# Low parts of the weights: every second quarter moved to VectorE, GpSimd's in four pieces of 256 columns

## The chip, the core and the metric

One NeuronCore of one Trainium2 chip runs the kernel. The metric is the device time of one execution in microseconds (us), given as the median of several executions. Engines are named as in the profile: PE is TensorE, DVE VectorE, ACT ScalarE, POOL GpSimd, SP SyncE.

## What is computed

Three transformer-like layers on 256 tokens of width 1024, all in float32. Layer 0 projects the normed tokens (`h @ w_in`), runs a gated unit, differential attention over 8 heads and attention over 256 memory tokens, and adds `concat(...) @ w_out`. Layer 1 does the same with a convolution of 31 taps, three attentions per head (compressed, selected, window) and memory attention. The last block is a retention layer beside a gated linear recurrence, merged and projected, and then a feed-forward part:

```python
x = x + jnp.concatenate([y_a, y_b, y_m], axis=-1) @ w_out        # layers 0 and 1
...
x = x + mix @ w_out[l]                                           # last block
h = rms_norm_2(x, norm2_w[l])
up = h @ ffn_w_up[l]
gate, val = jnp.split(up, [D_FF], axis=-1)
gate = causal_depthwise_conv(gate, ffn_conv_w[l], ffn_conv_b[l])
x = x + (jax.nn.gelu(gate) * val) @ ffn_w_down[l]
```

The change touches none of this arithmetic. It concerns how every weight matrix is brought in.

## The kernel before

**Weights in two parts.** PE multiplies in a reduced float32 format (F32R). To keep float32 accuracy each weight `w` is split into `w_hi` (rounded) and `w_lo = w - w_hi`, the sources likewise, and `products` (L430 to L437) issues three matmuls for each product: hi by hi, hi by lo, lo by hi. Weights come in 126 **halves** (`HALVES`, L84), each a block of 2048 columns per partition, itself two **quarters** of 1024 columns. Quarter `q` belongs to half `q // 2`, so the odd quarter is the second one of its half. For each quarter:

- SP loads it into one of four slots of `raw` (L402 to L406). The load of quarter `q` waits until the low part of quarter `q - 4` is made, because that is the last reader of the slot.
- ACT copies it to `w_hi` (L868), one instruction of 128x1024. `w_hi` and `w_lo` have three slots of a half each, so half `j` waits until PE has finished half `j - 3`.
- POOL subtracts, `w_lo = raw - w_hi` (L1807), one instruction of 128x1024, as soon as the `w_hi` of that quarter is there.

PE's `begin(half)` waits for the low parts of both quarters (`wait_half`, L363).

**The order of the work** is written by hand for each engine, and each runs its list in order. PE's list sets the rest: it records for each result (`ring.after[name]`) how many halves it has begun by then. ACT calls `split_to(after + LEAD)` ahead of each wait for a result, with LEAD = 2, so that the two halves that follow are split before it waits. DVE has a `split_to` as well, which only keeps the count (L1171). POOL's list holds nothing but the low parts, 20 small powers for the norms (`rstd`, L1841) and the taps of one channel group of the convolution (L1818, L1820). Ahead of each norm it makes the low parts up to `norm_level`, the count that DVE had when it asked for the norm; otherwise it runs freely behind ACT.

**The stages**, with the times of the profile: memory and layer 0 projections 0 to 142 us (halves kv0, kv1, b_q, b_k, m_qg0, b_v; DVE norms and rotates q and k between them, `grouped_norm` L1232 to L1239 and `rope` L1250 to L1255), layer 0 attention 142 to 291 (20 units, with eight halves of projections as filler of PE), its output projection to 331, layer 1 projections 331 to 437 (d_q, dkv1, dkv2, cmp_w1, m_qg1), layer 1 attention and convolution 437 to 607, output to 665, the recurrence's projections and convolution 665 to 760, recurrence and retention 760 to 850, merging 850 to 985, feed-forward 985 to 1210 (36 halves, from `up_g0` on).

**What DVE does at a result.** `arrive` and `settle` in DVE's part call `split_to(ring.after[name] + LEAD)` and then wait for the result. `chunk_settled(name)` is `settle` for both halves of a block. A norm (`scale_from`, `grouped_norm`, `norm_rows`) waits for POOL's `rstd` and has no such call in it, and neither have the rotation and the scalar chain at L1600 to L1623.

Of the kernel before, what the change touches and what calls it, by code (L numbers as in the profile page):

```python
# [21 lines left out]
HALF = KT * HC  # L22
QUARTER = HALF // 2
RAW_SLOTS = 4
SPLIT_SLOTS = 3
# [185 lines left out]
def build(nc, early_d, late_d, positions_d, x_d, mem_d, blocks_d, out_d):  # L211
# [4 lines left out]
    with ExitStack() as ctx:  # L216
# [86 lines left out]
        w_hi_ready = sem("w_hi_ready")  # L303
        w_lo_ready = sem("w_lo_ready")
        SRC = ([f"{n}{j}" for n in ("mem", "x0_") for j in range(4)] + ["ym0", "ya0_0", "ya0_1", "yb0_0", "yb0_1"]
# [55 lines left out]
        stored = sem("stored")  # L361

        def wait_half(eng, half):  # L363
            eng.wait_ge(w_lo_ready, 2 * (half_index[half] + 1))

# [31 lines left out]
        @block_.sync  # L397
        def _(sp):
            sp.dma_start(rows[:, :, 0:D], mem_d.rearrange("(t p) d -> p t d", p=P)).then_inc(loaded["mem"], 16)
            sp.dma_start(early[:, :], early_d).then_inc(loaded["early"], 16)  # L400
            sp.dma_start(x[:, :, :], x_d.rearrange("(t p) d -> p t d", p=P)).then_inc(loaded["x"], 16)
            sp.dma_start(positions[:, :], positions_d).then_inc(loaded["positions"], 16)  # L402
            for q in range(2 * len(HALVES)):
                if q >= RAW_SLOTS:
                    sp.wait_ge(w_lo_ready, q - RAW_SLOTS + 1)
                sp.dma_start(raw[:, q % RAW_SLOTS, :], blocks_d[q]).then_inc(quarter_landed[q % RAW_SLOTS], 16)  # L406
            sp.wait_ge(out_ready, 1)
            sp.dma_start(out_d.rearrange("(t p) d -> p t d", p=P), h_rows[:, :, :]).then_inc(stored, 16)
            sp.wait_ge(stored, 16)
# [756 lines left out]
        def _(vec):  # L1166
            link = Chain(vec, vec_chain)
            V = nc.vector
            split = [0]

            def split_to(n):  # L1171

                split[0] = max(split[0], min(n, len(HALVES)))

            def arrive(ring, name):
# [621 lines left out]
        def _(pool):  # L1797
# [3 lines left out]
            def split_to(n):  # L1801

                while split[0] < min(n, len(HALVES)):
                    j = split[0]
                    for q in (2 * j, 2 * j + 1):
                        pool.wait_ge(w_hi_ready, q + 1)
                        nc.gpsimd.tensor_tensor(split_part(w_lo, q), raw[:, q % RAW_SLOTS, :],  # L1807
                                                split_part(w_hi, q).bitcast(F32), ALU.subtract).then_inc(w_lo_ready, 1)
                    split[0] += 1
# [158 lines left out]
```

## Time and profile before

| what | value |
|---|---|
| median of 3 runs | 1212.63 us (1211.46, 1212.63, 1213.42) |
| span of the profiled execution | 1210.2 us; from span to median 2.4 us lie around it |
| PE, DVE, ACT, POOL busy | 969.2, 632.4, 464.0, 703.9 us |
| low parts on POOL (L1807) | 252 instructions, 625.2 us |
| mean granted TensorE clock | 0.865 |
| HBM read | 137.32 MB, mean 114 GB/s |

The profiled execution's own device time is not given apart from the three runs; the span runs from its first to its last instruction. A stretch "331:437" is in us from the start of the span. A row of a timeline gives the start, the duration (several instructions in a row are merged, "x4"), the engine, the line, and in brackets the idle time before it and what ended it.

### The profile page before, as it was taken

To read this page: it belongs to the slowest core of one execution; us is meant where nothing else is said; L and a number is where in the kernel's file an instruction comes from. 1 tells how busy PE (TensorE), PEld (TensorE's weight loads), DVE (VectorE), ACT (ScalarE), POOL (GpSimd) and SP (SyncE) were. 2 spreads that over 40 slices of the span, in tenths; PEclk is the share of its full clock that TensorE was granted. 3 is DMA by queue.
4 is the path that set the end of the run, shared out by engine and by line. 5 is a ranking of instruction groups with operands and counts; after the bars stand their busy time and mean duration, and the time that the engine had idled before them with its cause. 6 is when DMAs were issued, how large, how long until landed. Compare 5 with 4: busy or idle time off the path is not lost.

```text
span 1210.2 us, 16805 instructions
## 1 busy us (share of the span) xinstructions
PE 969.2 (80%) x6760; PEld 913.5 (75%) x6760; DVE 632.4 (52%) x994; ACT 464.0 (38%) x754; POOL 703.9 (58%) x338
## 2 busy tenths in 40 slices
PE   3784777886788869767476997795999869999995
PEld 2784766776788858656466997795999869999994
DVE  3677656566238156888852997346012325333331
ACT  4532143442332225223133444634443334444441
POOL 5477433334466424555534768435967747988883
PEclk9997786988886679867677998898999879999998
DMA  7233322222334312211133445222645534655651
GB/s 266 86 122 105 105 70 70 71 70 70 105 92 137 103 53 75 66 35 35 35 103 118 144 136 175 71 103 87 192 157 161 155 110 149 193 183 183 180 187 51
DMA packets 37613, 139.45 MB, mean 115 GB/s; under 512 B 4256, under 2 KB 4256, under 8 KB 37280
## 3 DMA queue, kind: packets, MB, share of 16 engines
q1 hardware_dynamic: 37392, 136.97, 36.5%
q10 hardware_dynamic: 144, 1.41, 0.3%
q8 instruction: 53, 0.87, 0.3%
q14 instruction: 24, 0.20, 0.1%
HBM read 137.32 MB, written 1.05 MB: 114 GB/s over the span
## 4 chain that ended last, share of the span: by engine, by line
PE 46%; DVE 27%; issue 9%; POOL 9%; ACT 7%; DMA 1%; DVEq 0%; SPq 0%; ACTq 0%; POOLq 0%
PE psum L435 14%; PE psum L436 13%; PE psum L437 13%; POOL w_lo L1807 6%; DVE h_rows L1546 4%; POOL rstd L1841 3%; DVE logits L1368 2%; DVE h_rows L1641 2%; PE psum L486 2%; PE psum L541 2%; ACT logits L925 1%; DVE row_scale L1364 1%; ACT w_hi L868 1%; DVE rows L1239 1%; DVE rows L1236 1%
## 5 line engine op out<-in xcount | busy, mean ns | idle before, releaser
L1807 POOL TENSOR_TENSOR w_lo<-raw,w_hi 128x1024 fp32r<-128x1024 f32 x252 | 625.2, 2511 | 385.2 <-ACT w_hi L868 384.4
L868 ACT ACTIVATE w_hi<-raw 128x1024 fp32r<-128x1024 f32 x252 | 254.6, 1052 | 134.9 <-PE psum L437 95.0
L435 PE MATMUL psum<-h_hi,w_hi 128*128 128x256 f32 x768 | 223.2, 291 | 13.6 <-POOL w_lo L1807 9.5
L435 PE MATMUL psum<-w_hi,h_hi 128*128 128x256 f32 (+1 forms) x672 | 212.3, 316 | 19.1 <-POOL w_lo L1807 9.4
L436 PE MATMUL psum<-h_lo,w_hi 128*128 128x256 f32 x768 | 221.0, 288 | 0.0
L437 PE MATMUL psum<-h_hi,w_lo 128*128 128x256 f32 x768 | 220.8, 287 | 0.0
L436 PE MATMUL psum<-w_lo,h_hi 128*128 128x256 f32 (+1 forms) x672 | 205.6, 306 | 0.0
L437 PE MATMUL psum<-w_hi,h_lo 128*128 128x256 f32 (+1 forms) x672 | 205.0, 305 | 0.0
L435 PEld LDWEIGHTS psum<-w_hi,h_hi 128*128 128x128 f32 x672 | 145.9, 217 | 33.4 <-issue 22.6
L435 PEld LDWEIGHTS psum<-h_hi,w_hi 128*128 128x128 f32 x768 | 151.3, 197 | 18.6 <-issue 13.5
L436 PEld LDWEIGHTS psum<-h_lo,w_hi 128*128 128x128 f32 x768 | 151.5, 197 | 0.2
L437 PEld LDWEIGHTS psum<-h_hi,w_lo 128*128 128x128 f32 x768 | 151.2, 197 | 0.0
L436 PEld LDWEIGHTS psum<-w_lo,h_hi 128*128 128x128 f32 x672 | 146.5, 218 | 0.0
L437 PEld LDWEIGHTS psum<-w_hi,h_lo 128*128 128x128 f32 x672 | 145.6, 217 | 0.0
L435 PE MATMUL psum<-w_hi,y_hi 128*128 128x256 f32 (+2 forms) x416 | 133.2, 323 | 10.4 <-DVE y_lo L1211 4.6
L436 PE MATMUL psum<-w_lo,y_hi 128*128 128x256 f32 (+2 forms) x416 | 132.3, 321 | 0.0
L437 PE MATMUL psum<-w_hi,y_lo 128*128 128x256 f32 (+2 forms) x416 | 132.1, 320 | 0.0
L925 ACT ACTIVATE logits<-logits,neg_max 128x128 f32<-128x128 f32 (+2 forms) x96 | 41.4, 431 | 176.4 <-DVE neg_max L1355 113.2
L1841 POOL TENSOR_TENSOR rstd<-mean_sq,minus_half 128x2 f32<-128x2 f32 (+4 forms) x20 | 34.1, 1705 | 103.2 <-DVE mean_sq L1223 103.1
L435 PEld LDWEIGHTS psum<-w_hi,y_hi 128*128 128x128 f32 (+1 forms) x416 | 81.6, 197 | 15.2 <-DVE y_lo L1211 4.8
L486 PE MATMUL psum<-early,rows 128*128 128x128 f32 x116 | 25.8, 383 | 73.4 <-DVE rows L1255 28.4
L437 PEld LDWEIGHTS psum<-w_hi,y_lo 128*128 128x128 f32 (+1 forms) x416 | 81.7, 197 | 3.8
(255 smaller groups left out, 1396.5 us busy)
## 6 DMA issues: line engine op xcount, KB each, us to landing
raw<-in_blocks SPq DMA_DIRECT2D x252, 512.0 KB, 3.5
early<-in_early SPq DMA_DIRECT2D x1, 1647.0 KB, 8.5
attention<-in_late ACTq DMA_DIRECT2D x1, 1380.0 KB, 5.8
rows<-in_mem SPq DMA_DIRECT2D x1, 1024.0 KB, 5.1
x<-in_x SPq DMA_DIRECT2D x1, 1024.0 KB, 10.5
out_x<-h_rows SPq DMA_DIRECT2D x1, 1024.0 KB, 4.0
positions<-in_positions SPq DMA_DIRECT2D x1, 1.0 KB, 10.3
```

Of the source, the lines that this page charges most:

```text
L435: nc.tensor.matmul(out, lhs[0], rhs[0], start=start, stop=False, skip_group_check=shared_bank)
L436: nc.tensor.matmul(out, lhs[0], rhs[1], start=False, stop=False, skip_group_check=shared_bank)
L437: return nc.tensor.matmul(out, lhs[1], rhs[0], start=False, stop=stop, skip_group_check=shared_bank)
L486: mm = nc.tensor.transpose(bank[:, at:at + P], tiles(j, t), ident)
L541: mm = nc.tensor.matmul(psum[:, SCORE_BANK + score.slot(i), u.seg(t)], q[:, t * P:(t + 1) * P], k[:, 0:u.keys[t]], start=True, stop=True)
L868: nc.scalar.activation(split_part(w_hi, q), raw[:, q % RAW_SLOTS, :], ACT.Copy).then_inc(w_hi_ready, 1)
L925: ins = nc.scalar.activation(logits[:, i % 3, u.seg(t)], logits[:, i % 3, u.seg(t)], ACT.Exp, bias=neg_max[:, i % 2, t:t + 1], scale=-1.0, ...
L1368: ins = V.tensor_scalar(e, e, w[:, t:t + 1], None, ALU.mult)
L1546: ins = V.scalar_tensor_tensor(dst, src, w, dst, ALU.mult, ALU.add)
L1641: ins = V.scalar_tensor_tensor(xc(f)[:, lag:], tile_of(3072, f)[:, 0:S - lag], w, xc(f)[:, lag:], ALU.mult, ALU.add)
L1807: nc.gpsimd.tensor_tensor(split_part(w_lo, q), raw[:, q % RAW_SLOTS, :], split_part(w_hi, q).bitcast(F32), ALU.subtract).then_inc(w_lo_rea ...
L1841: rstd_ready.mark(nc.gpsimd.tensor_tensor(rstd[:, n % 2, 0:width], mean_sq[:, n % 2, 0:width], minus_half[:, 0:width], ALU.pow), name, pool)
```

## The change

DVE makes the low part of every odd quarter up to the feed-forward part, in one instruction of 128x1024. `SHARED` is twice the index of `("up_g0", 0)`, that is 180 quarters, of which 90 are odd. DVE makes them in its own `split_to`: when that is called with `n`, it makes those of the halves up to number `n - 2` (`lowered < split - 1`), one half less than ACT and POOL have with the same `n`. POOL skips those and cuts each of the 162 that it keeps (90 even ones and the 72 of the feed-forward part) into four instructions of 256 columns, the last of which raises the semaphore. The one semaphore for low parts becomes two, and PE and SP wait for the one that belongs to the quarter.

```diff
--- before.py
+++ after.py
@@ -21,6 +21,7 @@
 HC = CH // 2
 HALF = KT * HC
 QUARTER = HALF // 2
+LO_COLS = 256
 RAW_SLOTS = 4
 SPLIT_SLOTS = 3
 LEAD = 2
@@ -301,7 +302,7 @@
         loaded = {n: sem(f"{n}_loaded") for n in ("early", "mem", "x", "positions", "late")}
         quarter_landed = [sem(f"quarter_landed{i}") for i in range(RAW_SLOTS)]
         w_hi_ready = sem("w_hi_ready")
-        w_lo_ready = sem("w_lo_ready")
+        lo_by_pool, lo_by_vector = sem("lo_by_pool"), sem("lo_by_vector")
         SRC = ([f"{n}{j}" for n in ("mem", "x0_") for j in range(4)] + ["ym0", "ya0_0", "ya0_1", "yb0_0", "yb0_1"]
                + [f"x1_{j}" for j in range(4)] + ["cmp", "ym1", "yb1_0", "yb1_1", "ya1_0", "ya1_1"]
                + [f"x2_{j}" for j in range(4)] + ["xc", "lru_y"] + [f"ret_y{j}" for j in range(4)]
@@ -360,8 +361,21 @@
         vec_chain, act_chain, pool_chain = sem("vec_chain"), sem("act_chain"), sem("pool_chain")
         stored = sem("stored")
 
+        SHARED = 2 * half_index[("up_g0", 0)]
+
+        def of_vector(q):
+            return q < SHARED and q % 2 == 1
+
+        def lo_made(eng, q):
+            n = sum(of_vector(i) for i in range(q + 1))
+            if of_vector(q):
+                eng.wait_ge(lo_by_vector, n)
+            else:
+                eng.wait_ge(lo_by_pool, q + 1 - n)
+
         def wait_half(eng, half):
-            eng.wait_ge(w_lo_ready, 2 * (half_index[half] + 1))
+            for q in (2 * half_index[half], 2 * half_index[half] + 1):
+                lo_made(eng, q)
 
         def split_part(w, q):
 
@@ -402,7 +416,7 @@
             sp.dma_start(positions[:, :], positions_d).then_inc(loaded["positions"], 16)
             for q in range(2 * len(HALVES)):
                 if q >= RAW_SLOTS:
-                    sp.wait_ge(w_lo_ready, q - RAW_SLOTS + 1)
+                    lo_made(sp, q - RAW_SLOTS)
                 sp.dma_start(raw[:, q % RAW_SLOTS, :], blocks_d[q]).then_inc(quarter_landed[q % RAW_SLOTS], 16)
             sp.wait_ge(out_ready, 1)
             sp.dma_start(out_d.rearrange("(t p) d -> p t d", p=P), h_rows[:, :, :]).then_inc(stored, 16)
@@ -1166,11 +1180,18 @@
         def _(vec):
             link = Chain(vec, vec_chain)
             V = nc.vector
-            split = [0]
+            split, lowered = [0], [0]
 
             def split_to(n):
 
                 split[0] = max(split[0], min(n, len(HALVES)))
+                while lowered[0] < split[0] - 1:
+                    for q in (2 * lowered[0], 2 * lowered[0] + 1):
+                        if of_vector(q):
+                            vec.wait_ge(w_hi_ready, q + 1)
+                            V.tensor_tensor(split_part(w_lo, q), raw[:, q % RAW_SLOTS, :],
+                                            split_part(w_hi, q).bitcast(F32), ALU.subtract).then_inc(lo_by_vector, 1)
+                    lowered[0] += 1
 
             def arrive(ring, name):
                 split_to(ring.after[name] + LEAD)
@@ -1803,9 +1824,14 @@
                 while split[0] < min(n, len(HALVES)):
                     j = split[0]
                     for q in (2 * j, 2 * j + 1):
+                        if of_vector(q):
+                            continue
                         pool.wait_ge(w_hi_ready, q + 1)
-                        nc.gpsimd.tensor_tensor(split_part(w_lo, q), raw[:, q % RAW_SLOTS, :],
-                                                split_part(w_hi, q).bitcast(F32), ALU.subtract).then_inc(w_lo_ready, 1)
+                        lo, full, hi = split_part(w_lo, q), raw[:, q % RAW_SLOTS, :], split_part(w_hi, q)
+                        for c in range(0, QUARTER, LO_COLS):
+                            at = slice(c, c + LO_COLS)
+                            ins = nc.gpsimd.tensor_tensor(lo[:, at], full[:, at], hi[:, at].bitcast(F32), ALU.subtract)
+                        ins.then_inc(lo_by_pool, 1)
                     split[0] += 1
 
             link(nc.gpsimd.memset(minus_half[:, :], -0.5))
```

## Rows read from the trace of the kernel before

**Rows 1.** The page, part 4: shares of the chain that ended last
```profile
PE 46%; DVE 27%; issue 9%; POOL 9%; ACT 7%; DMA 1%; DVEq 0%; SPq 0%; ACTq 0%; POOLq 0%
```

**Rows 2.** Stretches: length, then busy us of PE, PEld, DVE, ACT, POOL
```profile
0.00:142.00 142.00, 87.34 (x636) 84.85 (x636) 91.03 (x98) 52.07 (x71) 89.67 (x40) 0.89 0.44 142
...
437.00:607.00 170.00, 124.94 (x732) 108.73 (x732) 136.64 (x289) 59.29 (x166) 82.22 (x77) 0.78 0.17 50
...
985.00:1210.00 225.00, 208.94 (x1453) 196.29 (x1452) 81.10 (x135) 91.41 (x105) 167.36 (x69) 0.96 0.50 155
```

**Rows 3.** GpSimd, groups by shape: busy us, mean ns, idle before
```profile
L1807 POOL TENSOR_TENSOR w_lo<-raw,w_hi 128x1024 fp32r<-128x1024 f32 x252 | 625.2, 2511 | 385.2 <-ACT w_hi L868 384.4
L1820 POOL TENSOR_TENSOR h_rows<-h_rows,rope_tmp 128x256 f32<-128x256 f32 x29 | 22.9, 790 | 2.3
L1818 POOL TENSOR_TENSOR rope_tmp<-rows,early 128x256 f32<-128x256 f32 x30 | 20.1, 670 | 2.0
```

**Rows 4.** VectorE, groups by shape: busy us, mean ns, idle before
```profile
L1718 DVE TENSOR_TENSOR scratch<-h_rows 128x1024 f32<-128x1024 f32 x2 | 2.5, 1225 | 0.1
```

**Rows 5.** Timeline of VectorE, 655:850 (start, us, instruction)
```profile
668.42 2.38 DVE L1619 TENSOR_SCALAR scratch<-scratch 128x8 f32<-128x8 f32 x1
...
673.18 0.17 DVE L1619 TENSOR_SCALAR scratch<-scratch 128x8 f32<-128x8 f32 x1
```

**Rows 6.** Timeline of ScalarE, 20:80 and 80:150: copies of finished halves
```profile
54.29 0.60 ACT L917 ACTIVATE attention<-psum 128x512 f32<-128x512 f32 x1 [3.12 <-PE psum L437]
...
88.25 0.60 ACT L917 ACTIVATE rows<-psum 128x512 f32<-128x512 f32 x1 [3.12 <-PE psum L437]
```

**Rows 7.** Timeline of VectorE, 20:80 and 80:150
```profile
57.51 4.96 DVE L1239 SCALAR_TENSOR_TENSOR attention<-attention,early 128x256 f32<-128x256 f32 x2
...
91.85 5.46 DVE L1239 SCALAR_TENSOR_TENSOR rows<-rows,early 128x512 f32<-128x512 f32 x2
...
102.20 0.69 DVE L1265 COPY q_t<-psum 128x512 f32<-128x512 f32 x1 [1.28 <-PE psum L486]
```

**Rows 8.** Timeline of ScalarE, 345:440: copies of dkv1, second half, and dkv2
```profile
354.77 0.60 ACT L917 ACTIVATE rows<-psum 128x512 f32<-128x512 f32 x1 [3.12 <-PE psum L437]
...
360.53 0.60 ACT L917 ACTIVATE rows<-psum 128x512 f32<-128x512 f32 x1 [3.12 <-PE psum L437]
...
385.25 0.21 ACT L917 ACTIVATE rows<-psum 128x48 f32<-128x48 f32 x1 [4.37 <-PE psum L437]
```

**Rows 9.** Timeline of VectorE, 345:440
```profile
359.02 5.51 DVE L1239 SCALAR_TENSOR_TENSOR rows<-rows,early 128x512 f32<-128x512 f32 x2
...
393.77 0.19 DVE L1485 TENSOR_SCALAR gates<-gates 128x48 f32<-128x48 f32 x1
```

**Rows 10.** Timeline of VectorE, 655:850, and of ScalarE there
```profile
690.92 17.96 DVE L1641 SCALAR_TENSOR_TENSOR h_rows<-rows,attention,h_rows 128x255 f32<-128x255 f32 x12
...
746.90 1.42 DVE L1265 COPY q_t<-psum 128x512 f32<-128x512 f32 x2
...
800.42 0.56 DVE L1677 TENSOR_TENSOR probs_t<-psum,attention 128x384 f32<-128x384 f32 x1 [24.20 <-PE psum L790]
...
844.63 1.41 DVE L1709 SCALAR_TENSOR_TENSOR rows<-act_tmp,psum 128x512 f32<-128x512 f32 x2
...
712.89 0.60 ACT L917 ACTIVATE rows<-psum 128x512 f32<-128x512 f32 x1 [3.12 <-PE psum L437]
```

**Rows 11.** Stretches again, GpSimd instructions that write w_lo alone
```profile
142.00:291.00 149.00, 43.74 (x19) 0.84 0.22 68
...
437.00:607.00 170.00, 37.96 (x16) 0.78 0.17 50
```

**Rows 12.** Feed-forward: ScalarE, GpSimd and VectorE timelines, 1000:1012
```profile
1003.02 2.01 ACT L868 ACTIVATE w_hi<-raw 128x1024 fp32r<-128x1024 f32 x2
...
1004.16 4.78 POOL L1807 TENSOR_TENSOR w_lo<-raw,w_hi 128x1024 fp32r<-128x1024 f32 x2 [8.04 <-ACT w_hi L868]
...
1010.89 0.69 DVE L1773 TENSOR_TENSOR rows<-psum,rows 128x512 f32<-128x512 f32 x1 [2.81 <-issue]
```

## Prediction

> **What bounds the kernel now.** The chain that ended last is 46% PE, 27% DVE and 9% POOL [rows 1]. By stretch it changes: in the feed-forward part PE is busy 209 of 225 us, in the first 142 us only 87, in layer 1's attention DVE is busy 137 of 170 us [rows 2]. POOL is never short of time over all: ahead of its low parts it sat idle for 385 us, waiting for ACT [rows 3]. What it costs is seen on DVE. The same instruction of 8 columns took 2.38 us while a low part ran and 0.17 us beside none [rows 5]: it waits for POOL's whole instruction, whose mean is 2.51 us [rows 3]. In the norm of q two multiplications of 512 columns took 5.46 us together [rows 7]; at the undisturbed rate of 1225 ns for 1024 columns [rows 4] they would take 1.3. The change aims at these waits.
>
> **What is added and removed.** 90 low parts leave POOL (90 x 2.51 = 226 us of its time) and come to DVE as 90 instructions of 128x1024; a subtraction-like one with two SBUF operands took 1225 ns [rows 4], so 110 us. It can't be hidden as such: DVE works through its list in order, and what stands behind the new instruction waits. It also waits for `w_hi`, but that is a half behind ACT and mostly there. POOL's 162 others become 648 pieces of 256 columns. The nearest rows are the convolution's taps, 670 and 790 ns with DVE against them [rows 3]; a quarter of 2.4 us plus a tenth for the start is 0.67, and neighbours overlap slightly, so I take 2.55 us for four, bounds 2.3 and 3.2 (4 x 790). A DVE instruction then waits at most about 0.65 us in place of 2.4.
>
> **The order is the main term.** PE may begin a half only when both quarters are low. POOL used to run freely ahead. DVE makes its quarter inside `split_to`, thus only where it next asks for a PE result, and one half later than the count says: when it asks for the last result of which PE had begun `n` halves, it makes the low part of half number `n` and no further. Before a norm, a rotation or the scalar chain it has therefore made the first half of the next block, never the second. PE then holds that second half until DVE is through the norm. Before, the second half ran beside the norm; now it runs after it. A hold costs a low part (1.25), the half itself (copies 354.77 and 360.53 are 5.76 apart [rows 8]) and about 1.5 us because the granted clock is at the lower of its two levels for some us after PE has idled (it is 0.89 over the first stretch [rows 2]): 8.5 us. Against it stands the relief of the norm.
>
> First stretch: kv1's second half was copied at 54.29, the norm of mk0 ended at 57.51 + 4.96 = 62.5 [rows 6, 7]; b_k's second was copied at 88.25, q was turned at 102.2 [rows 6, 7]. Both were free work and are now behind. The same holds for b_q, m_qg0 and b_v: five holds. Each norm loses most of its waits: q's two gain rows alone fall from 5.46 to some 2 us, and with the rest of the norm I credit 5 us each. 5 x (8.5 - 5) = **+17**, bounds +8 and +25.
>
> Layer 1: dkv1's second half is held by the norm of dq, but that norm is relieved by 6 (5.51 us for two multiplications [rows 9]) and PE had waited for it anyway: small. dkv2's second half, copied at 385.25 and thus begun at 379.5 [rows 8], must now wait for the norm of dk, which ended at 393.77 [rows 9]; shifted by +5 through the first hold and relieved by 9 it ends at 389.5, plus 1.25 is 390.8. That is 11.3 late, the compression's two halves stand behind it, and the clock adds 1: **+12**, bounds +6 and +18.
>
> Recurrence: PE had copied r_k by 712.89 while DVE was still in its convolution and reached the turned rows at 746.9 [rows 10]. The convolution shows what relief there is (12 instructions of 255 columns in 17.96 us [rows 10], for which some 5 us would do at the rate of rows 4): over scalars, convolution and rotation about 33 us. But x_lru0, x_lru1, r_q and r_k each wait with their second half (6.5 to 8 us each, 28 in all), and three halves of y_lru in a row follow the rotation, 17 us. 28 + 17 - 33 = **+12**, bounds 0 and +22. Retention: g_ret0's second half comes behind the scan and g_ret1's behind the group norm (DVE there until 844.63 [rows 10]). r_v0 starts late too, though DVE then had 24.2 us of idle time [rows 10] that covers most. 2 x 8.5 less 6.5 of gaps that PE had anyway: **+10.5**, bounds +3 and +16.
>
> Attention has no holds: DVE asks for a result in every unit, and a half lasts for two units and more, so that its low part is made ahead. DVE's waits are at most POOL's time there, 43.7 and 38.0 us [rows 11], and these halve. By the rows of single instructions I credit 9 and 17 us on the chain; the eight low parts at 1.5 us with their own wait take back 7 (PE shares the chain in layer 0) and 12: **-2** and **-5**. The two output projections hold half a piece each, **+3** with the relief of their norms; merging **+2** (DVE there reaches the result about when PE wants the half).
>
> Feed-forward: the chain is ACT's copy at 1003.02, two low parts from 1004.16 in 4.78 us, done at 1008.94; the half before it was read by DVE at 1010.89 [rows 12]. So 1.9 us are to spare for each half, and two quarters at +0.15 use 0.3: **0**, covered by PE's own 5.8 us. DVE takes none of these.
>
> Sum: 17 + 12 + 12 + 10.5 - 2 - 5 + 3 + 2 = +49.5. Against the span of 1210.2 that is 1259.7; with the 2.4 us that the median has above the span, **1262 us**.
>
> **Rivals.**
> 1. *The relief wins* (faster). If PE were not held, or the holds fell into time that it idled anyway, what is left is the relief: 25 us of norms in the first stretch, 10 in layer 1, some 10 in the recurrence (PE bound there), 7 in attention, less 7 for the rest: 1212.6 - 45 = 1168. It decides if a hold costs under 5 us rather than 8.5. For it speaks that every wait of rows 5 and 7 is real; against it that the halves in question were finished well before the norm ended [rows 6, 7], so that they can't be free now. 6%. The Trainium skill (GPSIMD Engine Reference, Performance versus the Vector engine) says that VectorE does elementwise work about twice as fast, and that using it stays the rule. By that rule alone this rival would come true; the rates in this trace agree with it (2.51 against 1.23 us), but it says nothing of where in a list the work stands.
> 2. *Holds half as dear.* The relief shortens the norms by more and the idle clock costs nothing: holds at 6.5 and relief at 6 in the first stretch, +6 in layer 1 and +5 for each of the last two: 1212.6 + 20 = 1233. 16%.
> 3. *GpSimd's pieces become the bound in the feed-forward part.* At 790 ns a piece [rows 3] a half costs POOL 6.3 us, while PE needs 5.8 (209 us busy [rows 2] for 36 halves). 36 x 0.5 = +18: 1280. It decides above 2.85 us a quarter. The in-place taps speak for it, the cheaper taps of 670 ns against. 12%. A sentence of the Trainium skill stands with it: the GPSIMD Engine Reference (Elementwise, side-by-side) puts software dispatch and a join of eight cores on each instruction, and 4497 ns on 2048 columns. An estimate from that page and the row of 1024 columns would be 0.3 us fixed for each piece, 3.3 us a quarter and, by the same sum, 1290 us; the taps of 670 ns in this trace speak against so large a fixed part.
> 4. *The held quarter starves the loads.* Its `raw` slot stays taken, SP stops, ACT stands at the next `w_hi` with its copies behind it. Were a copy (1.0 us [rows 12]) and half a us of load uncovered in each of ten holds, that is +15: 1277. 6%.
>
> **How the numbers follow.** The forecast has 60%. The range leaves out rival 1 and the tails: from 1228 (rival 2 and its lower bounds) to 1286 (rival 3). 0.2% is about what a measurement of this kernel can tell from no change. Faster by more than that: rival 1 and a corner of rival 2, 7%; within it, 2%; slower, 91%.
>
> **What would show it.** Right: PE's idle time before matmuls with `w_lo` is put down to DVE's subtraction, some 12 waits of 5 to 13 us, at kv1, b_q, b_k, m_qg0, b_v, dkv2, x_lru, r_q, r_k, y_lru, g_ret; the stretch up to attention ends near 159; L1364 and L1368 fall to near their undisturbed times; PE still has next to no idle time in the feed-forward part; POOL's pieces are near 0.65. Wrong: attention begins at 142 or before (no holds), pieces above 0.75 and PE idle in the feed-forward part (rival 3), or the attention stretches shrink by over 30 us together (relief larger than I take it).

## The result and the profile after

The changed kernel takes **1259.91 us** (median of 4 runs, 1259.43 to 1262.02) beside 1212.05 for the kernel before (4 runs, 1209.95 to 1213.42): a ratio of 1.0399, 95% interval 1.0385 to 1.0414. It is slower by 47.9 us. The span of the profiled execution went from 1210.2 to 1257.6 us.

The page of the changed kernel, part 4, the chain by engine and by line (answers to [rows 1]):

```profile
PE 40%; DVE 24%; POOL 15%; issue 12%; ACT 7%; DMA 1%; DVEq 0%; SPq 0%; ACTq 0%; POOLq 0%
POOL w_lo L1833 12%; PE psum L449 12%; PE psum L450 11%; PE psum L451 11%; DVE h_rows L1567 3%; POOL rstd L1867 2%; DVE w_lo L1192 2%; ACT logits L939 2%; PE psum L500 1%; PE psum L555 1%; DVE logits L1389 1%; DVE h_rows L1662 1%; DVE y_lo 
```

PE's share fell from 46% to 40% and POOL's rose from 9% to 15%. VectorE's own low part (L1192) has only 2%. The chain alone would send a reader to GpSimd. What holds PE is seen in another view, the waits of PE in the changed kernel (total us, times, longest):

```profile
PE psum L449 <- DVE w_lo L1192: 128.1, 18, 13.0
PE psum L565 <- DVE logits L1389: 53.8, 19, 7.9
...
PE psum L449 <- POOL w_lo L1833: 3.2, 4, 2.7
```

Eighteen times PE stood ahead of a half, 128.1 us in all, until VectorE had made its quarter; for GpSimd's quarters it waited 3.2 us. Ahead of all 18, VectorE had begun that low part within 0.04 us of the instruction before it in its list, so `w_hi` was there: what came late was VectorE's turn, not a load or a copy. The same view of the first 157 us and of 783 to 896, the retention:

```profile
PE psum L449 <- DVE w_lo L1192: 42.5, 5, 13.0
```

```profile
PE psum L449 <- DVE w_lo L1192: 29.3, 4, 9.1
```
The chain gives that time to what went on ahead of the low part. Of the wait that ends at 58.95 us it puts only the last 1.64 us on L1192, and behind the wait that ends at 100.48 it names GpSimd's `rstd` (5.44 us) and eight of its pieces (7.56). GpSimd's 12% are mostly the feed-forward part: from 1112 to 1228 us the chain is its low parts alone. In e6 below, where the quarters of that part are whole, the chain has

```profile
PE 51%; DVE 23%; issue 12%; ACT 7%; POOL 5%; DMA 1%; DVEq 0%; SPq 0%; ACTq 0%; POOLq 0%
```

Groups by shape of GpSimd, then of VectorE, after:

```profile
L1833 POOL TENSOR_TENSOR w_lo<-raw,w_hi 128x256 fp32r<-128x256 f32 x648 | 538.7, 867 | 466.2 <-ACT w_hi L882 465.1
```

```profile
L1192 DVE TENSOR_TENSOR w_lo<-raw,w_hi 128x1024 fp32r<-128x1024 f32 x90 | 128.0, 1437 | 58.8 <-ACT w_hi L882 50.0 <-ACT rows L931 6.8
```

GpSimd has 538.7 us of low parts where it had 625.2 [rows 3], for 162 quarters in place of 252. VectorE has 128.0 for its 90, 1437 ns each where 1225 was taken [rows 4]. The stretches that answer to [rows 2], their ends moved with the stages (us, then busy us of PE, PEld, DVE, ACT, POOL, granted clock, DMA share, GB/s):

```profile
0.00:157.00 157.00, 91.12 (x640) 88.49 (x640) 75.93 (x111) 52.20 (x71) 71.35 (x68) 0.85 0.35 128
452.00:622.00 170.00, 130.22 (x748) 113.14 (x748) 134.79 (x301) 59.88 (x167) 73.51 (x93) 0.76 0.15 50
1026.00:1257.00 231.00, 212.09 (x1456) 196.83 (x1455) 70.92 (x135) 92.35 (x105) 195.07 (x273) 0.95 0.50 151
```

Up to the start of attention (144.6 us before, 157.2 after) PE was busy 89.3 and 91.3 us: of the 12.6 us that this part grew, 10.6 are idle time.

**One hold, seen whole.** VectorE in the changed kernel, around the norm of mk0 (start, duration in us, instruction, idle time before it):

```profile
54.17 1.25 DVE L1257 TENSOR_TENSOR attention<-attention,rstd 128x512 f32<-128x512 f32 x1 [1.82 <-POOL rstd L1867]
55.45 1.69 DVE L1260 SCALAR_TENSOR_TENSOR attention<-attention,early 128x256 f32<-128x256 f32 x2
57.18 3.29 DVE L1192 TENSOR_TENSOR w_lo<-raw,w_hi 128x1024 fp32r<-128x1024 f32 x2
67.41 0.69 DVE L1253 TENSOR_TENSOR scratch<-attention 128x512 f32<-128x512 f32 x1 [6.94 <-ACT attention L931]
```

and PE there:

```profile
58.95 0.55 PE L449 MATMUL psum<-w_hi,y_hi 128*128 128x256 f32 x1 [9.41 <-DVE w_lo L1192]
```

The two gain rows take 1.69 us where they took 4.96 [rows 7], and the row ahead of them 1.25 where the kernel before has

```profile
54.61 2.87 DVE L1236 TENSOR_TENSOR attention<-attention,rstd 128x512 f32<-128x512 f32 x1 [1.82 <-POOL rstd L1841]
```

That is the relief, 4.9 us: the norm ends at 57.14 and not at 62.47, of which 0.4 is an earlier start. Behind it stands VectorE's low part; the first of the two at 57.18 ends some 1.6 us later, and only then, at 58.95, can PE begin kv1's second half, after 9.41 us of idling. VectorE then has nothing to do for 6.94 us, until that half's result has been copied. **The two engines, which ran side by side, take turns.** The recurrence shows it three times in a row (VectorE after, 696 to 737, rows with the idle time before them in brackets):

```profile
696.10 1.38 DVE L1659 TENSOR_SCALAR h_rows<-rows,attention 128x256 f32<-128x256 f32 x4 [6.44 <-ACT rows L1079]
697.52 8.28 DVE L1662 SCALAR_TENSOR_TENSOR h_rows<-rows,attention,h_rows 128x255 f32<-128x255 f32 x12
705.83 2.76 DVE L1192 TENSOR_TENSOR w_lo<-raw,w_hi 128x1024 fp32r<-128x1024 f32 x2
716.02 1.39 DVE L1659 TENSOR_SCALAR h_rows<-rows,attention 128x256 f32<-128x256 f32 x4 [7.43 <-ACT rows L1079]
717.45 8.28 DVE L1662 SCALAR_TENSOR_TENSOR h_rows<-rows,attention,h_rows 128x255 f32<-128x255 f32 x12
725.76 2.76 DVE L1192 TENSOR_TENSOR w_lo<-raw,w_hi 128x1024 fp32r<-128x1024 f32 x2
736.18 0.69 DVE L1271 TENSOR_TENSOR rows<-rows,cos 128x512 f32<-128x512 f32 x1 [7.66 <-ACT rows L931]
```

Twelve taps take 8.28 us, two low parts 2.76, and then VectorE waits 7.43 and 7.66 us for the half that it had held back. In the kernel before, the last of these halves, r_k's, was copied at 712.89, 34 us ahead of what VectorE did with it at 746.90 [rows 10].

### The profile page after: what moved, and what is told of

Read it like the earlier page. It is cut to its first block, busy times and chain, and to the rows that moved or that the text cites. A ratio compares the mean times of both kernels' runs of the same rounds, so it can differ in the third digit from the quotient of the medians.

```text
span 1257.6 us, 17339 instructions
## 1 busy us (share of the span) xinstructions
PE 970.6 (77%) x6760; PEld 914.0 (73%) x6760; DVE 617.3 (49%) x1084; ACT 466.5 (37%) x754; POOL 621.9 (49%) x734
## 4 chain that ended last, share of the span: by engine, by line
PE 40%; DVE 24%; POOL 15%; issue 12%; ACT 7%; DMA 1%; DVEq 0%; SPq 0%; ACTq 0%; POOLq 0%
POOL w_lo L1833 12%; PE psum L449 12%; PE psum L450 11%; PE psum L451 11%; DVE h_rows L1567 3%; POOL rstd L1867 2%; DVE w_lo L1192 2%; ACT logits L939 2%; PE psum L500 1%; PE psum L555 1%; DVE logits L1389 1%; DVE h_rows L1662 1%; DVE y_lo L1232 1%; PE psum L572 1%; DVE neg_max L1376 1%
## 5 line engine op out<-in xcount | busy, mean ns | idle before, releaser
L1833 POOL TENSOR_TENSOR w_lo<-raw,w_hi 128x256 fp32r<-128x256 f32 x648 | 538.7, 867 | 466.2 <-ACT w_hi L882 465.1
L449 PE MATMUL psum<-w_hi,h_hi 128*128 128x256 f32 (+1 forms) x672 | 215.3, 320 | 94.6 <-DVE w_lo L1192 88.8
L449 PEld LDWEIGHTS psum<-w_hi,h_hi 128*128 128x128 f32 x672 | 148.7, 221 | 109.1 <-issue 102.4
L450 PE MATMUL psum<-w_lo,h_hi 128*128 128x256 f32 (+1 forms) x672 | 208.3, 310 | 0.0
L451 PE MATMUL psum<-w_hi,h_lo 128*128 128x256 f32 (+1 forms) x672 | 207.6, 309 | 0.0
L449 PEld LDWEIGHTS psum<-h_hi,w_hi 128*128 128x128 f32 x768 | 152.0, 198 | 26.2 <-issue 21.3
L1192 DVE TENSOR_TENSOR w_lo<-raw,w_hi 128x1024 fp32r<-128x1024 f32 x90 | 128.0, 1437 | 58.8 <-ACT w_hi L882 50.0
L450 PEld LDWEIGHTS psum<-w_lo,h_hi 128*128 128x128 f32 x672 | 149.3, 222 | 0.0
L451 PEld LDWEIGHTS psum<-w_hi,h_lo 128*128 128x128 f32 x672 | 148.6, 221 | 0.0
## 6 DMA issues: line engine op xcount, KB each, us to landing
x<-in_x SPq DMA_DIRECT2D x1, 1024.0 KB, 10.6
```

Source lines behind the costliest of these rows:

```text
L449: nc.tensor.matmul(out, lhs[0], rhs[0], start=start, stop=False, skip_group_check=shared_bank)
L450: nc.tensor.matmul(out, lhs[0], rhs[1], start=False, stop=False, skip_group_check=shared_bank)
L451: return nc.tensor.matmul(out, lhs[1], rhs[0], start=False, stop=stop, skip_group_check=shared_bank)
L1192: V.tensor_tensor(split_part(w_lo, q), raw[:, q % RAW_SLOTS, :], split_part(w_hi, q).bitcast(F32), ALU.subtract).then_inc(lo_by_vector, 1)
L1833: ins = nc.gpsimd.tensor_tensor(lo[:, at], full[:, at], hi[:, at].bitcast(F32), ALU.subtract)
```

## The experiments

All were compared with the kernel before, run on the same chip beside them (1211.1 to 1212.1 us). "Held" means that a VectorE quarter is made one half late, which is what the `- 1` in `split_to` does; "FFN" is the feed-forward part. The kernel before differs by up to 1 us between the chips, so differences to it carry that much.

| kernel | VectorE's share | held | GpSimd's pieces | us | ratio to before, 95% |
|---|---|---|---|---|---|
| before | none | | 1024 columns | 1212.1 | 1 |
| after | all but FFN | yes | 256 | 1259.9 | 1.0385 to 1.0414 |
| e1_no_lag | all but FFN | in attention | 256 | 1164.8 | 0.9595 to 0.963 |
| e2_one_piece | all but FFN | yes | 1024 | 1295.9 | 1.0665 to 1.0725 |
| e3_pieces_only | none | | 256 | 1176.6 | 0.969 to 0.973 |
| e6_ffn_whole | all but FFN | yes | 256, FFN 1024 | 1254.6 | 1.0339 to 1.0374 |
| e8_no_lag_ffn_whole | all but FFN | in attention | 256, FFN 1024 | 1157.5 | 0.9536 to 0.957 |
| e11_one_hold | all but FFN | attention, one hold | 256, FFN 1024 | 1167.7 | 0.9618 to 0.9646 |
| e5_attention_only | attention | yes | 256, FFN 1024 | 1176.1 | 0.9686 to 0.9721 |
| e9_cols512 | as e8 | in attention | 512, FFN 1024 | 1175.6 | 0.967 to 0.9714 |
| e10_cols128 | as e8 | in attention | 128, FFN 1024 | 1153.3 | 0.9502 to 0.953 |
| e4_pieces_not_ffn | none | | 256, FFN 1024 | 1170.4 | 0.9642 to 0.9674 |
| e12_outside_no_lag | all but attention and FFN | no | 256, FFN 1024 | 1158.4 | 0.9543 to 0.9577 |
| e13_one_piece_no_lag | all but FFN | in attention | 1024 | 1193.9 | 0.9842 to 0.9898 |

**The lag alone.** My theory: the holds carry the loss. The rival: VectorE's 90 instructions in its list do.

```diff
-                while lowered[0] < split[0] - 1:
+                while lowered[0] < split[0] - behind[0]:
```

`behind[0]` is 1 inside `layer_units` (VectorE's loop over attention) and 0 elsewhere. By my reading of the lists the order would deadlock without the lag in attention too; that wasn't tried, and no run shows it.

> The change, but VectorE makes its low parts up to the full count (one half earlier) everywhere outside the two attention stretches, where the lag of one half stays. Theory H (the second half of a block is held behind a norm, a rotation or a scan because its low part stands behind them in VectorE's list): the holds go, which are worth 12.6 us in the first stretch, 15 in layer 1's projections, 21 in the recurrence's, 12 in the retention, about 60 us in all, less some waits of VectorE for ScalarE's copies: 1200 us, 1190 to 1215. Rival P (the four pieces on GpSimd are what costs): nothing changes, 1260. Rival L (the load slots held longer are what costs): loads still wait for VectorE's list, so at most a third comes back, 1240.

1164.8 us, 95.1 below the changed kernel, where 45 to 70 were expected: the right direction, and too little. I had taken the growth of the stages for the price of the holds; it is their price less the relief, and the relief stays when they go. Waits of PE:

```profile
PE psum L565 <- DVE logits L1389: 53.4, 18, 9.4
PE psum L500 <- DVE h_rows L1296: 17.6, 3, 5.9
PE psum L500 <- DVE rows L1276: 13.6, 3, 6.0
PE psum L449 <- POOL w_lo L1835: 11.3, 7, 4.1
```

Of the 128.1 us behind L1192, 7.0 in three waits are left. VectorE still makes its 90 low parts, and now waits 126.5 us for `w_hi` ahead of them, where it waited 50.0 with the lag. Even so the kernel is 46 us faster than before, so the rival falls.

**The pieces, both ways.** Whole quarters in the changed kernel, and pieces in the division of before:

```diff
-                        for c in range(0, QUARTER, LO_COLS):
-                            at = slice(c, c + LO_COLS)
+                        for c in range(0, QUARTER, QUARTER):
+                            at = slice(c, c + QUARTER)
```

> The change, but GpSimd makes each of its quarters in one instruction of 1024 columns. Theory H: the holds stay; the feed-forward part gets its 6 us back and VectorE's waits grow again to 2.4 us each, so 1262 us, 1255 to 1275. Rival P: back to 1212.

1295.9 us, 21 above the range: I had expected the pieces outside the feed-forward part to be worth some 8 us here, and they are worth 41.3 (1295.9 less e6's 1254.6, below). PE's waits for VectorE's quarter rise by 29.5 us:

```profile
PE psum L449 <- DVE w_lo L1192: 157.6, 19, 13.4
```

```diff
         def of_vector(q):
-            return q < SHARED and q % 2 == 1
+            return False
```

> The kernel before with GpSimd's low parts in four pieces of 256 columns, none moved to VectorE. Theory H: no hold exists, what stays is the relief of VectorE's waits (8 us in attention layer 0, up to 15 in layer 1, some 4 us in each norm where TensorE waits) against some 6 us in the feed-forward part: 1195 us, 1180 to 1208. Rival P: slower than before, 1225 to 1260, since GpSimd now needs 2.83 us for each of all 252 quarters.

1176.6 us: **the pieces alone are worth 34.5 us** (1211.1 beside it), twice the 17 that I expected and below my range.

**The feed-forward part.** Whole quarters only there:

```diff
-                        for c in range(0, QUARTER, LO_COLS):
-                            at = slice(c, c + LO_COLS)
+                        cols = LO_COLS if q < SHARED else QUARTER
+                        for c in range(0, QUARTER, cols):
+                            at = slice(c, c + cols)
```

> The change, but the quarters of the feed-forward part stay whole on GpSimd. The feed-forward part took 5.8 us more than before; if the pieces' pace (0.70 us from start to start, 5.6 us a half beside 5.4 to 5.8 of TensorE) is the cause, these come back and nothing else moves: 1254 us, 1251 to 1257. If that part only suffers from its later start or its clock: 1260.

1254.6 us, as expected, 5.4 below the changed kernel. GpSimd from 1032 us on in the changed kernel, and ScalarE's waits there:

```profile
L1833 POOL TENSOR_TENSOR w_lo<-raw,w_hi 128x256 fp32r<-128x256 f32 x272 | 194.4, 755 | 20.2 <-ACT w_hi L882 19.8
```

```profile
ACT rows L1168 <- DVE lam_tmp L1787: 48.2, 12, 8.1
ACT w_hi L882 <- DMA raw<-in_blocks: 37.6, 23, 3.8
```

The 68 quarters in this stretch take 194.4 / 68 = 2.86 us each. Raw slots come free so late that ScalarE waits 37.6 us for weights. With whole quarters (ScalarE's waits in e6, 1032 to 1251) that wait is down to 4.8 us, and ScalarE waits for PE instead:

```profile
ACT rows L1168 <- DVE lam_tmp L1787: 57.4, 12, 8.1
...
ACT w_hi L882 <- PE psum L451: 19.5, 9, 2.8
```

Two versions without VectorE's share or without the lag give the same: e3 to e4 6.2 us, e1 to e8 7.3.

**Lag off and feed-forward whole, together:**

> The kernel without the lag (outside attention), with the feed-forward quarters whole on GpSimd: the version that should beat both. If the effects add: 1164.8 less the 5.4 us that whole feed-forward quarters gave in the change, 1159 us, 1156 to 1163. If they don't add, because TensorE now waits less and GpSimd's pace matters more or less: 1163 or more.

1157.5 us: a hit, and 4.5% faster than before.

**One hold put back** into e8, from mk0's turn to the end of q's norm and rotation:

```diff
+            behind[0] = 1
             for l in range(2):
                 turn_in(f"mk{l}", mk_t[:, l])
...
                 normed.mark(rope(v, E("cos0"), E("sin0"), 4), name, vec)
+                behind[0] = 0
```

> As the run without the lag and with whole feed-forward quarters, but with the lag of one half put back at one place only, from the turned memory keys to the end of the norm and rotation of q, so that the second half of b_k alone is held. Theory H: one hold costs a low part, a half on TensorE and the low clock, 8.5 us, 6 to 10. Rival (a hold alone costs little, holds only hurt as a chain, through load slots and ScalarE standing behind each other): 0 to 3 us.

1167.7 us, +10.2: just above my theory's range, and far from the rival's. PE's waits between 60 and 120 us, with the hold (first) and in e8:

```profile
PE psum L449 <- DVE w_lo L1192: 13.0, 1, 13.0
PE psum L500 <- DVE rows L1276: 6.0, 1, 6.0
```

```profile
PE psum L500 <- DVE rows L1276: 10.7, 2, 5.9
```

The hold is one wait of 13.0 us, which takes the place of another of 4.7 (10.7 less 6.0). That is 8.3; the rest of the 10.2 isn't in these rows.

**Where VectorE's share pays.** Only in attention:

```diff
         def of_vector(q):
-            return q < SHARED and q % 2 == 1
+            j = q // 2
+            unit_fill = any(half_index[(fill[0], 0)] <= j <= half_index[(fill[-1], 1)]
+                            for fill in (L0_FILL, L1_FILL))
+            return unit_fill and q % 2 == 1
```

> VectorE makes only the odd quarters of the 16 halves that fill the two attention stretches, where it asks for a result in every unit; GpSimd makes all others, in four pieces up to the feed-forward part and whole there. Theory H: no hold exists; 1176.6 less 5.4 for the feed-forward part, less about 2 in layer 1's attention: 1169 us, 1165 to 1173. If VectorE's share pays outside attention too, the run without the lag stays some 10 us below this one.

1176.1 us, a miss: 3 above my range. Its base came later:

> The division of the kernel before: all quarters on GpSimd, in four pieces ahead of the feed-forward blocks, whole in them. The pieces alone everywhere gave 1176.6 us; whole quarters in the feed-forward blocks took 5.4 us off the changed kernel. If the parts add up: 1171 us (1169 to 1173). It is the base for the two versions that give VectorE a share only in a part of the kernel. If it comes out at 1176, the feed-forward part costs only where VectorE is late at its start.

1170.4 us, as expected. So the share in attention alone costs 5.7 us. Then everywhere but in attention, with no lag (`return q < SHARED and not unit_fill and q % 2 == 1`, and `while lowered[0] < split[0]`):

> VectorE takes every second quarter only outside the attention's filler work, each as soon as its half has been asked for (no lag), the feed-forward quarters whole. The theory: VectorE's share pays outside attention (the version with the share everywhere and no lag outside attention has 1157.5 us) and costs some 5 us in attention, where the share alone gave 1176.1 us against the pieces alone: 1150 to 1158 us. The rival, that the share in attention gives GpSimd room for its own rows and pays as soon as no hold follows from it: 1160 to 1166 us.

1158.4 us: between the two ranges, nearer to my theory's. Outside attention the share is worth 12.0 us (1170.4 to 1158.4). But adding it in attention (e8) changes 0.9 us, not 5, so it is neutral there. Why e5 loses 5.7 us, mostly behind attention (its gates projection begins 4.0 us later than e4's, its second attention only 0.9), stays open. That the share pays nothing in attention isn't for want of relief. The softmax scalings of 128x128, in e4 and then in e8:

```profile
L1389 DVE TENSOR_SCALAR logits<-logits,row_scale 128x128 f32<-128x128 f32 x24 | 12.8, 534 | 0.9
```

```profile
L1389 DVE TENSOR_SCALAR logits<-logits,row_scale 128x128 f32<-128x128 f32 x24 | 10.4, 434 | 0.9
```

They lose another 100 ns each, 2.4 us in this group. Against such gains stand 16 low parts of 1.5 us in VectorE's list; that these cancel them is argued from the sums and not shown by a run.

**The length of a piece,** in e8 (`cols = 512`, then 128, ahead of the feed-forward part):

> As the run without the lag and with whole feed-forward quarters, with two pieces of 512 columns instead of four of 256. If VectorE's wait is half a piece on average and only the piece's length counts: part of the pieces' gain is lost, 1159 + 10 = 1169 us, 1163 to 1180. If one cut is enough: within 2 us of 1159.

1175.6 us, 18 above e8 and inside the range.

> Same order as the version without the lag and with whole quarters in the feed-forward blocks (1157.5 us), but GpSimd's other quarters cut in eight pieces of 128 columns rather than four of 256. Two pieces of 512 gave 1175.6 us, 18 above four. The theory that what counts is the length of the one piece behind which a VectorE instruction waits: pieces of half the length take another part of the wait away, 1150 to 1157 us. The rival, that each instruction has a part of its own that doesn't shrink with its columns: four whole-quarter times of 2.41 us have become four of 0.74 us or 2.83 us a quarter, some 0.15 us for each piece added, so four more cost 0.6 us on each GpSimd quarter; where GpSimd's quarter sets the pace of a half this shows in full, 1157 to 1165 us, and GpSimd's busy time rises by about 50 us (some 80 to 90 quarters x 0.6 us).

**1153.3 us, the fastest of all**, 4.8% below the kernel before. Both mechanisms are there: GpSimd's time rises by 72 us (606.9 to 678.9, I had said 50) and VectorE's falls by 30 (635.8 to 605.3). Chain of e8, then of e10:

```profile
PE 50%; DVE 21%; issue 11%; ACT 8%; POOL 8%; DMA 1%; DVEq 0%; SPq 0%; ACTq 0%; POOLq 0%
```

```profile
PE 55%; DVE 18%; issue 9%; POOL 8%; ACT 7%; DMA 1%; DVEq 0%; SPq 0%; ACTq 0%; POOLq 0%
```

**Pieces and lag, are they one cost?** Whole quarters with the lag off:

> VectorE has every second quarter ahead of the feed-forward blocks and, outside attention, does it in the half's own turn (no lag); GpSimd's quarters are whole instructions everywhere. With the lag, whole quarters gave 1295.9 us against 1259.9 for four pieces (+36); without the lag, four pieces gave 1164.8 us, and 1157.5 with whole quarters in the feed-forward blocks alone. If pieces and lag cost each for itself: 1157.5 + 36 + 5 = 1199 us (1190 to 1205). The rival, that the lag's holds were dearer for the whole quarters ahead of which VectorE stood, so that the two are one cost: 1175 to 1188 us. Below 1212 (the kernel before) either way: VectorE's share alone, without pieces, would then already pay.

1193.9 us, in the range of two costs that add. It is also the longest piece in this order: from 1024 columns to 512, 256 and 128 the kernel gains 18, 18 and 4 us. A single wait halves each time (last section), but the kernel's gain isn't in proportion; why not, no run here isolates. With the feed-forward quarters whole throughout, the six combinations are (us):

| | no share | share, no lag | share, lag |
|---|---|---|---|
| 1024 columns | 1212.1 (before) | 1193.9 (e13) | 1295.9 (e2) |
| 256 columns | 1170.4 (e4) | 1157.5 (e8) | 1254.6 (e6) |

Down a column, pieces are worth 41.7, 36.4 and 41.3. Along a row, the share without lag 18.2 and 12.9; the lag costs 102.0 and 97.1. These are within some 5 us of a sum.

## Why the prediction came out right, and where it didn't

Forecast 1262.0, measured 1259.9. The sign, its cause (PE held by VectorE's quarter) and the sum were right. By stage the terms were not: five came out 28 us in all under the forecast and five 26 over it. That these cancel to 2 us is luck. The middle columns are the change in a stage's length against before, from the start of its first matmul to that of the next stage's, in the profiled executions; the last one is their difference, thus what the lag costs.

| stage, in the times of before | forecast | after | e1 (no lag) | lag |
|---|---|---|---|---|
| to attention, 0 to 144.6 | +17 | +12.6 | -15.7 | 28.3 |
| attention 0, to 279.9 | -2 | -14.1 | -15.0 | 0.9 |
| output projection 0, to 334.7 | +1.5 | +0.1 | -2.2 | 2.3 |
| layer 1 projections, to 436.9 | +12 | +16.8 | -0.3 | 17.1 |
| attention 1, to 614.4 | -5 | -6.2 | -7.4 | 1.2 |
| output projection 1, to 665.3 | +1.5 | +3.2 | +0.2 | 3.0 |
| recurrence, to 749.3 | +12 | +21.5 | -9.7 | 31.2 |
| retention, to 847.0 | +10.5 | +14.7 | -1.3 | 16.0 |
| merging, to 991.3 | +2 | -6.9 | -2.0 | -4.9 |
| feed-forward, to the end | 0 | +5.8 | +6.6 | -0.8 |
| sum | +49.5 | +47.5 | -46.8 | 94.3 |

The terms "hold" and "relief" of the forecast stand along VectorE's list, where it waits for the held half behind each norm or other piece of work. There they can be measured, as the length of the work (with its own waits for `rstd`) and as the time from its end to VectorE's next work, with the low parts in it (us, from the timelines of VectorE, before and after):

| | work | relief, forecast | between | holds, forecast |
|---|---|---|---|---|
| first stretch, five norms | 83.3 to 52.5 | 30.8, 25 | 2.7 to 47.7 | 45.0, 42.5 |
| recurrence: scalars, convolution, rotation | 77.2 to 38.7 | 38.5, 33 | 0.1 to 59.4 | 59.2, 45 |

- *First stretch, five holds.* Both terms were near, the relief 6 us too small and the holds 2.5; the net was 4 off. PE's own five waits, 2.3 to 13.0 us, sum to 42.5. Taking the holds away gave only 28.3, since without them the relief is no longer worth its full length: PE then waits for the norms themselves (e8 has 10.7 us of it between 60 and 120) or has enough to do. The one put back in e11, a wait of 13.0, cost 10.2.
- *Attention.* "Take back 7" failed in layer 0: the pieces alone give 15 us where I credited 9 (e3: -15.0), and VectorE's low parts take back 0.9 at most. In layer 1 I credited 17 for relief; e3 shows 5.0.
- *Recurrence.* The term that failed is the holds. The four between scalars and rotation cost 9.4, 10.2, 10.5 and 8.1 us, where I had 28 in all, and from there to the turned rows it took 21.3 where I had 17. VectorE makes two low parts at each of the four (2.8 us, not the 1.25 of one) and then waits 5.1 to 7.7 us for the half. The ends of these stretches, before and after:

```profile
742.54 4.33 DVE L1211 TENSOR_TENSOR y_lo<-h_rows,y_hi 128x2048 fp32r<-128x2048 f32 x1
```

```profile
754.52 2.72 DVE L1232 TENSOR_TENSOR y_lo<-h_rows,y_hi 128x2048 fp32r<-128x2048 f32 x1
778.52 1.42 DVE L1286 COPY q_t<-psum 128x512 f32<-128x512 f32 x2 [7.68 <-PE psum L500]
```

  The relief was there, more of it than forecast, though inside it the convolution was misjudged: I set it at 5 us per twelve taps, and it takes 8.28. I also missed that the second twelve took 5.07 already in the kernel before, where GpSimd had by then no low part to make; in the changed kernel it has, and they take 8.28 as well. The net came to +21.5, at the upper bound of 22. Without the holds the same relief is worth 9.7 us only, because PE has no more idle time to give up. The stretch before and in e1 (us, then busy us of PE, PEld, DVE, ACT, POOL, granted clock, DMA share, GB/s):

```profile
665.30:749.30 84.00, 74.75 (x592) 74.36 (x593) 81.29 (x81) 36.66 (x41) 65.75 (x26) 0.95 0.48 151
624.90:699.20 74.30, 73.01 (x592) 72.25 (x593) 58.88 (x93) 36.81 (x41) 49.46 (x49) 0.98 0.47 159
```

- *The clock.* I put 1.5 us of it into each hold, without a row that prices it. No run isolates it. What the profiles show is that PE's busy time rose by 2.0 us in the first stretch, over five holds, and from 74.75 to 80.57 in the recurrence, where the granted clock fell from 0.95 to 0.89.
- *Layer 1 and retention.* +16.8 and +14.7 lie inside their bounds (6 to 18, 3 to 16). Their terms weren't measured one by one.
- *Merging.* -6.9 against +2. With the share and no lag it is -2.0. Where the other 4.9 us come from I haven't found; a kernel that comes late to a stage finds loads and low parts further ahead, but no run isolates that.
- *Feed-forward.* My 2.55 us a quarter was too low: 2.86. I had said that rival 3 decides above 2.85, and at that edge it cost 5.4 to 7.3 us rather than the 18 of 3.16 us a quarter. "1.9 us to spare for each half" was read at a single half. Over 34 in a row the loads lost their lead (ScalarE's 37.6 us above), and from 1112 to 1228 us GpSimd made its pieces back to back on the chain. So rival 3 came true in part.
- *The predicted signs.* I had named some 12 waits of 5 to 13 us; there are 18 of 2.2 to 13.0. Attention began at 157.2, where I had said near 159. The two attention stretches shrank by 20 us together, under the 30 that would have spoken against me. Pieces near 0.65 us was wrong: their mean is 0.87 us, and 0.755 in the feed-forward part, just past the 0.75 that I had named as a sign of rival 3.

**Rival 1** (relief alone, 1168) met the total of the kernel in which VectorE holds nothing outside attention, 1164.8, but partly by luck. Of its terms 10 in the recurrence was right (9.7); the first stretch gave 15.7 for 25, layer 1's projections 0.3 for 10, and the two attention stretches 22.4 for 7. It was rightly given 6%, since it needs holds that cost nothing, and they cost 95. I failed to use this number later. For e1 I wrote 1190 to 1215 although my own rival put it at 1168. **Rival 2** needed holds half as dear; they cost as much as forecast in the first stretch and more in the recurrence. **Rival 4** (loads starve) happened and cost nothing that shows. ScalarE waited for weights in the changed kernel for

```profile
ACT w_hi L882 <- DMA raw<-in_blocks: 173.4, 44, 14.8
```

(36.5 in the kernel before), but none of PE's 18 waits for VectorE hangs on it: VectorE had `w_hi` each time, as said above. Slots held longer weren't tried by themselves.

## What to carry to other kernels

Balancing two engines by busy time says nothing of where the moved instruction stands in the other engine's list. An engine that runs freely ahead (GpSimd here, idle for 385 us) may be slow and yet keep none of its consumers waiting, while a fast one whose list is full of other waits holds back all that wait for it: moving the same 90 subtractions was worth -13 to -18 us when they stood at the point where they were asked for, and +84 us one step later. Before moving work, write down for each consumer what the new producer must finish first. And when an engine loses time to another one's long instructions, cut those first: that alone gave 41.7 of the 54.6 us that these versions gained by 256 columns.

## What the runs showed of the hardware

**The wait goes with the length of the other engine's one instruction.** The same VectorE instruction (normed rows times their factor, 128x1024, two SBUF inputs, x6) with GpSimd's low part in one, two, four and eight pieces; e13, e9, e8, e10 in turn:

```profile
L1257 DVE TENSOR_TENSOR rows<-rows,rstd 128x1024 f32<-128x1024 f32 x6 | 16.2, 2702 | 20.1 <-POOL rstd L1869 20.1
```

```profile
L1257 DVE TENSOR_TENSOR rows<-rows,rstd 128x1024 f32<-128x1024 f32 x6 | 11.8, 1970 | 20.1 <-POOL rstd L1870 20.1
```

```profile
L1257 DVE TENSOR_TENSOR rows<-rows,rstd 128x1024 f32<-128x1024 f32 x6 | 9.6, 1604 | 20.1 <-POOL rstd L1870 20.1
```

```profile
L1257 DVE TENSOR_TENSOR rows<-rows,rstd 128x1024 f32<-128x1024 f32 x6 | 8.5, 1420 | 20.1 <-POOL rstd L1870 20.1
```

The row before was

```profile
L1368 DVE TENSOR_SCALAR logits<-logits,row_scale 128x128 f32<-128x128 f32 x24 | 17.0, 708 | 0.9
L1236 DVE TENSOR_TENSOR rows<-rows,rstd 128x1024 f32<-128x1024 f32 x6 | 16.2, 2699 | 24.5 <-POOL rstd L1841 24.5
```

Less 1234 ns, a number fitted to them, the four leave 1468, 736, 370 and 186, each about half of the last. It lies near the 1225 ns that a like instruction took undisturbed [rows 4]. So some 1.23 us is the instruction by itself, and the rest is a wait that halves with the columns of GpSimd's one instruction. The Trainium skill (SBUF — State Buffer, Who interferes with whom) says that a VectorE instruction with two SBUF inputs contends with a GpSimd instruction that reads SBUF, and that the first to issue holds the shared ports for its whole instruction. These rows agree; that cutting the instruction is a remedy is what the runs add. The softmax scaling has one SBUF input beside a scalar, and is hit as well (708 ns before, 434 in e8).

**What a piece costs.** GpSimd's low parts by shape, e13, e9, e8, e10:

```profile
L1835 POOL TENSOR_TENSOR w_lo<-raw,w_hi 128x1024 fp32r<-128x1024 f32 x162 | 407.1, 2529 | 525.4 <-ACT w_hi L882 524.4
```

```profile
L1836 POOL TENSOR_TENSOR w_lo<-raw,w_hi 128x512 fp32r<-128x512 f32 x180 | 296.6, 1671 | 423.0 <-ACT w_hi L882 422.2
```

```profile
L1836 POOL TENSOR_TENSOR w_lo<-raw,w_hi 128x256 fp32r<-128x256 f32 x360 | 347.6, 997 | 369.8 <-ACT w_hi L882 369.1
```

```profile
L1836 POOL TENSOR_TENSOR w_lo<-raw,w_hi 128x128 fp32r<-128x128 f32 x720 | 422.1, 622 | 323.8 <-ACT w_hi L882 323.1
```

By busy time a quarter goes from 407.1 / 162 = 2.5 us to 3.3, 3.9 and 4.7 (the last three over 90 quarters), with its own waits for VectorE in it. In the feed-forward part, where VectorE hardly meets it, four pieces took 2.86 us for 2.45 (166.6 / 68 in e6): 0.41 / 3 = 0.14 us for each piece more. It is well under the 0.3 us that I had estimated from the figure of the Trainium skill (GPSIMD Engine Reference, Elementwise, side-by-side), and more than the tenth that I had taken. GpSimd waits as well: the mean of the changed kernel's 648 pieces is 867 ns, and 755 in the feed-forward part.
